# Front of the S5 mixer in another order: early gain diagonal, C copied by DVE, skip diagonal and one table product by POOL

## The edit

The loads of norm gain and skip vector move from ACT's queue (third and fourth there) to SyncE's, ahead of the constants. DVE forms Dg before the argument reduction of the sine instead of after it. The four copies of C out of PSUM (Q1) go from ACT to DVE, ahead of DVE's input powers, under a semaphore q_set. ACT squares two token columns (squares(1)) before the Q2 copies. The reciprocal of the token norms moves between two steps of DVE's first output powers. The skip diagonal dd and one product of the table TB go from DVE to POOL, and POOL signals ta_set after that product. After the front, ACT runs gather(0) ahead of weights_out(0), u_out(0) ahead of unscaled_weights(1), and mirror(0) ahead of kernel_out(0).

```diff
@@ -470,6 +470,7 @@
         ta_set = sem("ta_set")
         tb_squared = sem("tb_squared")
         powers = sem("powers")
+        q_set = sem("q_set")
         cs_in = sem("cs_in")
         lam_in = sem("lam_in")
         fgain_in = sem("fgain_in")
@@ -550,6 +551,8 @@
         @block.sync
         def _(sp):
             sp.dma_start(dtb[:, :], inp["s5_log_dt"].broadcast_to([P, G])).then_inc(s_dt, 16)
+            sp.dma_start(gd[:, 0], inp["norm_mix_gain"][0].rearrange("(g c) -> g c", c=GC)).then_inc(s_gd, 16)
+            sp.dma_start(gd[:, 1], inp["s5_d"][0].rearrange("(g c) -> g c", c=GC)).then_inc(s_gd, 16)
             sp.dma_start(cst[:, :], consts[:, 0:514]).then_inc(s_const, 16)
             sp.dma_start(Bn[:, 0], inp["s5_b_re"][0].rearrange("g n c -> g (n c)")).then_inc(s_bn, 16)
             sp.dma_start(Bn[:, 1], inp["s5_b_im"][0].rearrange("g n c -> g (n c)")).then_inc(s_bn, 16)
@@ -654,7 +657,7 @@
             def u_transposes(b):
                 pe.wait_ge(xg_set, b + 1)
                 if b == 0:
-                    pe.wait_ge(pro_act, 3)
+                    pe.wait_ge(q_set, 1)
                 else:
                     pe.wait_ge(u_set, b)
                     pe.wait_ge(k_copied, b)
@@ -1131,8 +1134,6 @@
 
             for i, name in enumerate(("s5_a_re", "s5_a_im")):
                 act.dma_start(an[:, i], inp[name][0].unsqueeze(1).broadcast_to([G, 2, NST])).then_inc(s_an, 16)
-            act.dma_start(gd[:, 0], inp["norm_mix_gain"][0].rearrange("(g c) -> g c", c=GC)).then_inc(s_gd, 16)
-            act.dma_start(gd[:, 1], inp["s5_d"][0].rearrange("(g c) -> g c", c=GC)).then_inc(s_gd, 16)
 
             act.wait_ge(ones_set, 1)
             nc.scalar.activation(lam_e[:, 0:1], eps_col, ACT.Exp)
@@ -1209,16 +1210,12 @@
             nc.scalar.activation(pairs(Bsw)[:, :, 1], pairs(Bst)[:, :, 0], ACT.Copy).then_inc(pro_act, 1)
             nc.scalar.activation(gdT[32:32 + GC], ps[32:32 + GC, 0, 0:G], ACT.Copy).then_inc(gd_out, 1)
             unscaled_weights(0)
-            act.wait_ge(pro_ps, 3)
-            for r in range(2):
-                ins = halves(Q1, r, ps_row[64 * r:64 * r + 64, 2048:3072].rearrange("p (q e c) -> p q e c", q=NP, e=2),
-                             (1.0, -1.0)[r])
-            ins.then_inc(pro_act, 1)
-            act.wait_ge(pro_act, 3)
+            squares(1)
+            act.wait_ge(q_set, 1)
             nc.scalar.activation(pairs(Q2)[:, :, 0], pairs(Q1)[:, :, 1], ACT.Copy)
             nc.scalar.activation(pairs(Q2)[:, :, 1], pairs(Q1)[:, :, 0], ACT.Copy, scale=-1.0).then_inc(pro_act, 1)
-            for q in range(1, 4):
-                squares(q)
+            squares(2)
+            squares(3)
             act.wait_ge(act_seq, T)
             nc.scalar.activation(ssq[:, 2], ssq[:, 0], ACT.Sqrt, bias=eps_col[0:NK], scale=1.0 / D).then_inc(x_sqrt, 1)
 
@@ -1276,16 +1273,16 @@
                     ins = nc.scalar.activation(o, ps[:, h, 0:4 * NK].rearrange("p (j k) -> p j k", j=4), ACT.Copy)
                 ins.then_inc(z_hi, 1)
 
+            gather(0)
             weights_out(0)
-            gather(0)
+            u_out(0)
             unscaled_weights(1)
-            u_out(0)
             decay(0)
             act.wait_ge(pro_ps, 4)
             nc.scalar.activation(PV[:, 0:352], ps[:, 0, 0:352], ACT.Copy)
             nc.scalar.activation(PV[:, 352:401], ps[:, 0, 384:433], ACT.Copy).then_inc(pv_set, 1)
+            mirror(0)
             kernel_out(0)
-            mirror(0)
             turn_out(0)
             gather(1)
             for b in range(CT):
@@ -1518,8 +1515,12 @@
             dve.wait_ge(s_const, 16)
             dve.wait_ge(pro_act_dt, 1)
             V.tensor_tensor(sm[:, 9], sm[:, 7], sm[:, 1], ALU.mult).then_inc(pro_dve_a, 1)
-            link(V.tensor_tensor(sm[:, 11], sm[:, 8], sm[:, 1], ALU.mult))
-
+            ins = V.tensor_tensor(sm[:, 11], sm[:, 8], sm[:, 1], ALU.mult)
+            dve.wait_ge(s_gd, 32)
+            V.tensor_tensor(Dg[:, :], ident[0:G, 0:G].unsqueeze(1).broadcast_to([G, GC, G]),
+                            gd[:, 0].unsqueeze(2).broadcast_to([G, GC, G]), ALU.mult)
+            V.tensor_tensor(gd[:, 1], gd[:, 1], gd[:, 0], ALU.mult).then_inc(dg_set, 1)
+            link(ins)
             link(V.tensor_scalar(sm[:, 12], sm[:, 11], 1.0 / TWO_PI, MAGIC, ALU.mult, ALU.add))
             link(V.tensor_scalar(sm[:, 13], sm[:, 12], MAGIC, None, ALU.subtract))
             link(V.scalar_tensor_tensor(sm[:, 14], sm[:, 13], -PI_A, sm[:, 11], ALU.mult, ALU.add))
@@ -1528,10 +1529,6 @@
             link(V.tensor_scalar(sm[:, 10], sm[:, 14], PI_MAX, -PI_MAX, ALU.min, ALU.max))
             link(V.scalar_tensor_tensor(sm[:, 15], sm[:, 10], -1.0, sm[:, 10], ALU.mult, ALU.max))
             V.tensor_scalar(sm[:, 6], sm[:, 15], -1.0, math.pi / 2, ALU.mult, ALU.add).then_inc(pro_dve_a, 1)
-            dve.wait_ge(s_gd, 32)
-            V.tensor_tensor(Dg[:, :], ident[0:G, 0:G].unsqueeze(1).broadcast_to([G, GC, G]),
-                            gd[:, 0].unsqueeze(2).broadcast_to([G, GC, G]), ALU.mult)
-            V.tensor_tensor(gd[:, 1], gd[:, 1], gd[:, 0], ALU.mult).then_inc(dg_set, 1)
             dve.wait_ge(pro_act_dt, 2)
             V.tensor_tensor(P1[:, 1], sm[:, 2], sm[:, 3], ALU.mult)
             link(V.tensor_tensor(P2[:, 1], sm[:, 2], sm[:, 4], ALU.mult))
@@ -1567,6 +1564,13 @@
             link(V.tensor_tensor(FP2[:, :], FP2[:, :], fs[1], ALU.add))
             V.memset(F2[:, :, 0], 0.0)
             V.memset(R[:, :, :, 0:1], 0.0).then_inc(kp_zero, 1)
+            dve.wait_ge(pro_ps, 3)
+            for r in range(2):
+                rows = ps_row[64 * r:64 * r + 64, 2048:3072].rearrange("p (q e c) -> p q e c", q=NP, e=2)
+                for e in range(2):
+                    o = Q1[64 * e:64 * e + 64].rearrange("p (q r) c -> p q r c", r=2)[:, :, r]
+                    ins = V.tensor_scalar(o, rows[:, :, e], (1.0, -1.0)[r], None, ALU.mult)
+            ins.then_inc(q_set, 1)
             dve.wait_ge(pro_act, 2)
             input_power(V, F1, P1, Bst, 0)
             input_power(V, F2, P2, Bsw, 0).then_inc(f_set, 1)
@@ -1585,27 +1589,23 @@
                 if b >= 2:
                     dve.wait_ge(y_ps, b - 1)
                 elif b == 0:
-                    dve.wait_ge(pro_act, 4)
+                    dve.wait_ge(q_set, 1)
                 output_power(E[:, b % 2], FP1, Q1, b)
 
             def output_powers(b):
                 t = tmpE[:, :].rearrange("p (g t c) -> p g t c", g=BG, t=n9)
+                if b == 0:
+                    dve.wait_ge(pro_act, 3)
                 link(output_power(t, FP2, Q2, b))
+                if b == 0:
+                    dve.wait_ge(x_sqrt, 1)
+                    V.memset(zin[:, :, 0:1], 0.0)
+                    V.reciprocal(ssq[:, 0], ssq[:, 2]).then_inc(xr_set, 1)
                 V.tensor_tensor(E[:, b % 2], E[:, b % 2], t, ALU.add).then_inc(e_set, 1)
                 dve.wait_ge(e_set, b + 1)
 
             output_product(0)
             output_powers(0)
-            dve.wait_ge(x_sqrt, 1)
-            V.memset(zin[:, :, 0:1], 0.0)
-            V.reciprocal(ssq[:, 0], ssq[:, 2]).then_inc(xr_set, 1)
-            dve.wait_ge(gd_out, 1)
-            V.tensor_tensor(dd, ident[32:32 + GC, 32:32 + GC].unsqueeze(1).broadcast_to([GC, G, GC]),
-                            gdT[32:32 + GC].unsqueeze(2).broadcast_to([GC, G, GC]), ALU.mult).then_inc(dd_set, 1)
-            dve.wait_ge(tb_squared, 1)
-            tb = lambda m: (TB1[:, :, m:m + 1], TB2[:, :, m:m + 1])
-            cmul(V, link, tb(3), tb(1), tb(2), [x[:, 0:NP].unsqueeze(2) for x in ts])
-
             def table(b):
 
                 o1, o2 = (x[:, b % 2, :, MID:MID + 40].rearrange("p g (a b) -> p g a b", b=8) for x in (T1, T2))
@@ -1940,7 +1940,13 @@
             pool.wait_ge(tb_squared, 1)
             entries(TA, 1, 1, 2)
             entries(TA, 1, 3, 4)
+            entries(TB, 1, 1, 2)
             V.memset(tp[0][:, 0:1], 0.0).then_inc(ta_set, 1)
+            pool.wait_ge(ta_set, 1)
+            pool.wait_ge(gd_out, 1)
+            V.tensor_tensor(dd, ident[32:32 + GC, 32:32 + GC].unsqueeze(1).broadcast_to([GC, G, GC]),
+                            gdT[32:32 + GC].unsqueeze(2).broadcast_to([GC, G, GC]), ALU.mult).then_inc(dd_set, 1)
+            pool.wait_ge(dd_set, 1)
             for b in range(1, CT):
                 pool.wait_ge(t_set, b)
                 pool.wait_ge(ft_ps, b)
```

## The computation

```python
h = jnp.concatenate([meta, x], axis=1)               # 528 x 1024
hn = rms_norm(h, norm_mix_gain[0])
# S5: 64 groups of 16 channels, 64 complex states each
dt = jnp.exp(log_dt)[:, None]
ab = exp(lr * dt) * (cos(li * dt) + i * sin(li * dt))
bb = ((ab - 1) / (lr + i * li)) * (b_re + i * b_im)
s[t] = ab * s[t - 1] + bb @ u[t]                     # associative scan over t
y = Re(c @ s) + d_skip * u
h = h + glu(gelu(y) @ w_glu + b_glu)                 # then conv FFN; then
# layer 2: differential attention and a second conv FFN; final rms_norm
```

## Where the time went without the edit

| what | value |
|---|---|
| median of 3 runs | 1314.66 us (1309.7 to 1315.55) |
| profiled execution | 1313.71 us, its span 1311.9 us |
| PE busy over the span | 1252.9 us (96%) |
| DVE, ACT, POOL busy | 764.3, 566.0, 603.1 us |
| PE busy, 25 to 40 us | 6.66 of 15.00 us, granted clock 0.74 |
| PE busy, 40 to 50 us | 7.65 of 10.00 us, granted clock 0.50 |
| PE busy, 160 us to the end | 1134.63 of 1152.00 us |

### One profiled run, no edit

The page is one execution under the profiler, slowest core; times in us unless marked ns, Lnnn a source line. Parts: engine busy times, 40 slices in busy tenths (PEclk is TensorE's granted clock), DMA queues, the critical chain, the costliest instruction groups (busy, mean ns, idle before and its releaser), DMA issues.

```text
span 1311.9 us, 26207 instructions
## 1 busy us (share of the span) xinstructions
PE 1252.9 (96%) x10291; PEld 1192.5 (91%) x10291; DVE 764.3 (58%) x1027; ACT 566.0 (43%) x951; POOL 603.1 (46%) x365
## 2 busy tenths in 40 slices
PE   4787999999999999999999999989999999999998
PEld 4676899999999999999988889979999999997886
DVE  6699522388888886111345555553488888882002
ACT  6867443433334343222556665633334343432113
POOL 5223376543444435665644545407644444344441
PEclk9689999999999999999999999999999999999999
DMA  9222342233332232333221211212332323332221
GB/s 168 48 61 51 88 113 85 66 91 96 96 96 80 82 94 88 101 88 108 69 79 49 64 51 49 65 32 66 97 96 85 93 79 95 96 96 96 97 94 67
DMA packets 179546, 108.88 MB, mean 83 GB/s; under 512 B 7164, under 2 KB 173837, under 8 KB 179213
## 3 DMA queue, kind: packets, MB, share of 16 engines
q1 hardware_dynamic: 178885, 107.29, 29.2%
q10 hardware_dynamic: 592, 0.60, 0.2%
HBM read 101.58 MB, written 2.10 MB: 79 GB/s over the span
## 4 chain that ended last, share of the span: by engine, by line
PE 35%; issue 31%; DVE 14%; POOL 14%; ACT 4%; DMA 1%; DVEq 1%; POOLq 0%; ACTq 0%; SPq 0%
PE ps L877 9%; POOL wL L301 9%; PE ps L926 9%; PE ps L769 7%; DVE cv L1735 4%; DVE cv L1741 2%; PE ps L963 2%; PE ps L1033 1%; POOL acc L1960 1%; POOL sqt L1959 1%; DVE cg L1748 1%; DVE u L1730 1%; DVE u L1731 1%; PE ps L314 1%; ACT actH L1348 1%
## 5 line engine op out<-in xcount | busy, mean ns | idle before, releaser
L301 POOL TENSOR_TENSOR wL<-raw,wH 128x1024 fp32r<-128x1024 f32 x182 | 445.2, 2457 | 556.8 <-ACT wH L297 540.6
L297 ACT ACTIVATE wH<-raw 128x1024 fp32r<-128x1024 f32 x182 | 186.4, 1048 | 238.8 <-PE ps L314 82.9
L314 PE MATMUL ps<-hgH,wH 128*128 128x264 f32 (+1 forms) x1408 | 285.5, 284 | 2.7 <-DVE hgL L1698 2.7
L314 PE MATMUL ps<-hgH,wL 128*128 128x264 f32 (+1 forms) x1408 | 285.3, 284 | 0.0
L314 PE MATMUL ps<-hgL,wH 128*128 128x264 f32 (+1 forms) x1408 | 285.1, 284 | 0.0
L314 PEld LDWEIGHTS ps<-hgH,wH 128*128 128x128 f32 x1408 | 218.9, 189 | 3.2 <-issue 3.0
L314 PEld LDWEIGHTS ps<-hgL,wH 128*128 128x128 f32 x1408 | 218.4, 189 | 0.0
L314 PEld LDWEIGHTS ps<-hgH,wL 128*128 128x128 f32 x1408 | 217.8, 189 | 0.0
L1346 ACT ACTIVATE cg<-cg 128x528 f32<-128x528 f32 (+1 forms) x44 | 28.2, 640 | 268.2 <-DVE cg L1741 268.2
L1735 DVE TENSOR_SCALAR cv<-u,PV 128x528 f32<-128x528 f32 (+1 forms) x44 | 111.3, 2529 | 0.0
L1741 DVE SCALAR_TENSOR_TENSOR cg<-u,PV,cg 128x528 f32<-128x528 f32 (+1 forms) x88 | 97.3, 1105 | 13.0 <-DVE cv L1735 6.7
(11 more groups left out here) (299 smaller groups left out, 2375.0 us busy)
## 6 DMA issues: line engine op xcount, KB each, us to landing
raw<-ffn_w_up SPq DMA_DIRECT2D x88, 512.0 KB, 3.8
raw<-ffn_w_down SPq DMA_DIRECT2D x38, 512.0 KB, 3.5
raw<-attn_w_qkv SPq DMA_DIRECT2D x24, 512.0 KB, 3.7
raw<-s_w_glu SPq DMA_DIRECT2D x16, 512.0 KB, 4.0
TT<-KD SPq DMA_DIRECT2D x64, 64.0 KB, 2.4
raw<-attn_w_o SPq DMA_DIRECT2D x8, 512.0 KB, 4.1
raw<-ffn_w_down SPq DMA_DIRECT2D x8, 384.0 KB, 3.4
xb<-x SPq DMA_DIRECT2D x8, 256.0 KB
```

The lines of the kernel that those rows point to most:

```text
L297: nc.scalar.activation(wH[:, slot, 0:nk], raw[:, slot % 2, 0:nk], ACT.Copy).then_inc(w_hi, 1)
L301: nc.gpsimd.tensor_tensor(wL[:, slot, 0:nk], raw[:, slot % 2, 0:nk], wH[:, slot, 0:nk].bitcast(F32), ALU.subtract).then_inc(w_lo, 1)
L314: mm = nc.tensor.matmul(ps[:, bank + b, 0:tw], w[:, slot, k, :], x[:, kt, t0:t0 + tw], start=first and k == 0 and s0, stop=last and k == n ...
```

## On the chip

Run time stayed within half a per cent, down by 0.32%.

The changed kernel takes 1309.55 us (median of 20 runs, 1307.19 to 1315.69) where the kernel before took 1314.47 us beside it (20 runs, 1309.7 to 1317.79). The ratio is 0.9968 with a 95% interval of 0.9958 to 0.9978, so 4.2 us less, 2.9 to 5.5. The profiled execution took 1309.14 us with a span of 1307.2 us, against 1313.71 and 1311.9 us before.

The account below looks back on a forecast made before the run. The prediction took one chain through the front to bound the kernel until about 45 us, with its gain handed through to the end. 3.5 + 0.5 + 0.3 - 0.5 = 3.8 us earlier gave 1310.8 us, between 1305.5 and 1315.5.

Parts of the forecast that it names:

- The chain that bounds the front: Until about 45 us: gain diagonal, B matmuls, ACT's copies, squares, reciprocal of token norms, gather, transposes, kernels, injected states, scan.
- C off ACT: On ACT between B copies and squares: the four C copies leave, a gain of 2.40 us.
- weights_out behind gather and mirror ahead of kernel_out: ACT after the square root: gather no longer behind weights_out, 1.09 us; first scan no longer waiting for mirrored table, 0.3 us.
- The diagonal about 1 us earlier, half of it reaching gather: Dg on DVE, waiting for its transfer until 9.94 us, starts perhaps 1 us earlier; about half reaches gather, 0.5 us.
- Joints on POOL and DVE: Cost of 0.5 us: output powers ending near the new square root, and POOL ending just ahead of the kernel products.
- The gain of the first scan is handed through to the end as it stands: After about 45 us DVE, later PE, is busy with unchanged work, so the first scan's whole gain reaches the end.
- The chances: For the whole time: faster by over 0.5% 0.17, within 0.5% 0.77, slower by over 0.5% 0.06.
- Within 0.5%: Case that the kernel's time changes by no more than 0.5% either way; chance 0.77.
- The way to the other side: Late constants delay the sine chain, DVE and POOL limit the front, gather and dd come 2 us later: 1317 us.

## Review

### Why the prediction was right, and which of its steps were not

The prediction was 1310.8 us, 3.8 us less than before; the kernel took 1309.55 us, ratio 0.9968. Amount and sign were right, the amount in part by luck: it was the balance of a front gain set too low (3.8 us forecast at the first scan, 6.32 measured) and a loss behind the front that it had not seen (2.4 us).

**Main cause.** ACT reaches the scaling of the tokens (gather) 5.73 us earlier, at 29.37 instead of 35.10 us, and with it the first scan comes 6.32 us earlier, at 36.77 instead of 43.09.

The two traces split the 5.73 us. ACT's copies of B start 3.13 us earlier (15.82 instead of 18.95), because the gain diagonal and the B matmuls do. From there to the square root ACT needs 2.04 us less: the 2.40 us of C copies are gone, and 0.61 us of waiting for DVE's copy of C has come in. From the square root to gather it needs 0.56 us less: about 1 us of weights_out now stands behind gather, and 0.42 us of waiting for the reciprocal has come in. The last 0.59 us lie between gather and scan: kernel products and injected states took 0.77 us less on PE (0.66 and 1.68 instead of 1.08 and 2.03 us) and the scan no longer waits 0.27 us for the mirrored table, against which stands the wait for POOL named below.

With one part put back at a time, the first scan came 1.87 us later (late diagonal), 2.53 later (C copied by ACT), 3.06 later (ACT's old order behind the root) and 1.17 earlier (POOL's work back on DVE): each sign is shown, the sizes are of one execution each and carry some 0.4 us of spread and TensorE's pace.

**The chain that bounds the front** was named rightly up to the kernel products: diagonal, B matmuls, ACT's copies and squares, root, gather, scan. In the changed kernel POOL joined it: the kernel products waited 1.61 us for POOL's skip diagonal, and the injected states behind them on PE ended last, at 36.67 us. The mirrored table, which needs POOL's and DVE's products, was ready at 36.21 us and was no longer on the chain.

**C off ACT, 2.40 us.** Right: with the copies back on ACT gather came 2.09 us later, which is the 2.40 us less most of ACT's 0.61 us of waiting for DVE's copy, and the first scan 2.53 us later.

**weights_out behind gather and mirror ahead of kernel_out, 1.09 + 0.3 us.** Too small: with the old order put back the first scan came 3.06 us later. The term was priced by the row of the kernel before, 1.09 us of copy. But with the root early, ACT with the old order waits 2.17 us for PE's input weights before it can copy, and gather starts at 32.12 instead of 29.37 us. The term held a wait that did not yet exist in the kernel before. Some 1.3 us of that wait are PE's slower pace in that one execution, which ended the same input weights at 31.11 instead of 29.81 us, so the part is worth perhaps 1.8 us (an estimate, 3.06 less 1.30).

**The diagonal about 1 us earlier, half of it reaching gather.** Too small: it starts 3.03 us earlier, at 6.91 instead of 9.94 us, and 1.87 us of that reached the first scan, as the run without it shows. The step that failed was that the constants, and with them the start of the front, would come up to 1 us later behind the gain transfers. PE's first matmuls, which need the constants and the two transfers of s5_a, started 0.81 us earlier, at 5.70 instead of 6.51 us, 1.8 us away from the forecast. By the profile's times from issue to landing the constants landed near 5.7 instead of 6.1 us (2.50 + 3.2 and 1.18 + 4.9), and the second transfer of s5_a, which came last in the kernel before and no longer has the gain transfers behind it on ACT's queue, at 4.2 instead of 6.4 (1.58 + 2.6 and 1.60 + 4.8). In the kernel before, the diagonal stood behind DVE's sine chain (7.84 to 9.57 us) and then waited for its transfer until 9.94 us, so both had to move, and both did.

**Joints on POOL and DVE, 0.5 us.** Too small: with skip diagonal and table product back on DVE the first scan came 1.17 us earlier (0.72 against a second profile with the changed kernel's front). The forecast had POOL end near 35 us, just ahead of the kernel products; it ended at 34.05 us, but they were held up 1.61 us by it. POOL's skip diagonal takes 1.92 us where DVE takes 1.22, and while it runs DVE's 160-element product takes 2.07 us instead of 0.32. The rotated table is ready at 35.65 us.

**The gain of the first scan is handed through to the end as it stands.** It is up to the first GLU product (6.07 us earlier). Then it fails: the first FFN product is only 3.7 us earlier in the profiled pair. In the last channel tile ACT has the split of a weight unit ahead of the last gelu, and the split waits 5.4 us for a transfer, so PE idles 2.06 us. It then runs 1.75 us of extra time at half clock, where the kernel before had lost 1.4 us (98.91 - 97.50) to the half clock at the start of the same stretch (granted clock 0.55 from 142.5 to 145 us). 2.06 + 1.75 - 1.41 = 2.4 us, which is 6.07 - 3.7. With the last gelu ahead of the split the changed kernel took 1305.22 us, 4.3 us less by the medians (ratio 0.9932 instead of 0.9968), and the kernel before with the same edit 1310.83 us. The difference is then 5.6 us, and 5.6 to 5.7 us at the second scan and at the first FFN product: with that wait out of the way on both sides the gain does pass through.

**The chances.** Within 0.5% was the likeliest case and came. **The way to the other side**, late constants making DVE and POOL the limit, did not occur: the constants came early. POOL did come onto the chain, and cost about a sixth of what the other three parts gave (1.17 of 7.46 us).

What stays open: why that transfer took 4.2 us in three of the eight profiled executions and 5.3 to 5.7 us in five, and why the kernel before gains 3.9 us from the gelu's new place although neither of its profiles shows PE idle there. The times alone do not tell the four single-part runs from each other (1308.7 to 1310.3 us, intervals overlapping); their sizes are read from the first scan of one profile each.

### What to carry to other kernels

Price a reordering on an in-order engine by the waits that will stand there once the rest of the change has moved, not by the duration that the old profile shows. Follow an early gain to the next place where one engine's list holds a wait for a transfer ahead of work that another engine needs: here two lines in the other order were worth as much as the whole front. When parts of a change are put back one at a time, compare several milestones in the trace as well as the time, and a second profile of the same code: here the parts added up to within 0.03 us at the first scan, but missed the whole by 0.8 us at gather and by 1.9 us at the second scan, and the same front differed by 0.3 to 0.5 us between two executions.

### What the runs showed of the hardware

- DVE and POOL slowed each other. DVE's product of two SBUF tiles of 160 elements took 2.07 us while POOL's two-input product of 1.92 us ran, and 0.32 us with that product on DVE; POOL's first 32-element product of TB took 1.35 us beside DVE's sum of 1152 elements, and the five behind it 0.25 to 0.29 us. In the run with C back on ACT it went the other way: that DVE sum began 0.45 us into POOL's product and took 2.68 us instead of 1.30. In all three cases the one that began first ended first. The Trainium skill, GPSIMD Engine Reference, section Specifications, says that POOL's SBUF interfaces are shared with VectorE, with contention for DVE instructions that have two SBUF inputs; the traces agree.
- With the two gain transfers on SyncE's queue ahead of the constants, the constants landed 3.0 to 3.4 us after their issue at 2.50 to 2.52 us, and the second transfer of s5_a 2.6 us after its issue near 1.6 us. With the gain transfers on ACT's queue behind s5_a, it was 4.6 to 4.9 us after 1.18 us for the constants and 4.5 to 4.8 us after 1.6 us for s5_a. PE's first matmuls, which need both, started at 5.60 to 5.93 us in the five kernels with the new queue order and at 6.20 to 6.51 us in the three with the old one. Why the same transfers took less time is not shown.
- TensorE's granted clock fell to its half level (1.2 GHz) after an idle time of 2.06 us in the changed kernel: mean 0.81 in 145 to 150 us and 0.85 in 150 to 155, although PE was busy again from 147.50 on. Without that idle time the same ten microseconds show 1.00, and the stretch of GLU products 97.47 us of busy time instead of 99.22. The same fall came behind the idle times of 2.38 and 2.18 us (0.56 in 150 to 152.5 us and 0.50 in 147.5 to 150), and not behind the one of 0.88 us (1.00). An idle time of 2 us is not needed for it: in the kernel before the clock was 0.55 from 142.5 to 145 us behind waits of 1.14 and 0.51 us, after PE had been busy 3.35 of the 5.00 us before. Busy windows of the changed kernel, then of the one with gelu first:

```profile
145.00:150.00 5.00, 2.94 (x21) 2.73 (x20) 0.52 (x1) 3.73 (x6) 2.36 (x1) 0.81 0.12 36
150.00:155.00 5.00, 5.00 (x38) 5.00 (x37) 1.19 (x3) 1.63 (x3) 2.38 (x1) 0.85 0.53 150
```

```profile
145.00:150.00 5.00, 5.00 (x47) 5.00 (x47) 1.83 (x3) 3.01 (x4) 3.34 (x2) 1.00 0.10 31
150.00:155.00 5.00, 5.00 (x43) 5.00 (x43) 0.00 (x0) 1.98 (x2) 1.43 (x1) 1.00 0.72 210
```

In the changed kernel the idle time of 2.06 us and the half clock behind it thus cost 3.8 us together.
